# Reordering the tail of a decoder step: gate products, sums and norms after the experts

**Trace summary.** How to read it: one execution, slowest core, us unless ns; L and a number is a source line. 1 busy time by engine, 2 the same in 40 slices (tenths; PEclk the granted TensorE clock), 3 DMA queues, 4 the chain that set the end, 5 groups by cost and what they waited for, 6 DMA issues and landing times.

```text
span 868.1 us, 10808 instructions
## 1 busy us (share of the span) xinstructions
PE 713.3 (82%) x4252; PEld 433.7 (50%) x4252; DVE 277.1 (32%) x467; ACT 184.4 (21%) x280; POOL 101.5 (12%) x161
## 2 busy tenths in 40 slices
PE   6999999999999589998777777777777777772895
PEld 6988899989998223332222222222222222221685
DVE  6455578565432811111010010010100101004874
ACT  6333211223324220000000000000000000004566
POOL 0500000000001122221211112112111121100000
PEclk9999999999999799999999999999999999996898
DMA  9542126522604859999999999999999999994201
GB/s 364 207 154 74 50 78 252 229 111 83 283 2 157 324 208 371 421 424 426 425 426 428 425 426 429 423 427 426 427 426 427 426 425 426 429 422 176 108 26 73
DMA packets 30577, 257.05 MB, mean 296 GB/s; under 512 B 6108, under 2 KB 6668, under 8 KB 16328
## 3 DMA queue, kind: packets, MB, share of 16 engines
q1 hardware_dynamic: 22784, 237.17, 66.2%
q0 software_dynamic: 6896, 17.96, 5.4%
q10 hardware_dynamic: 864, 1.46, 0.4%
HBM read 249.76 MB, written 15.06 MB: 305 GB/s over the span
## 4 chain that ended last, share of the span: by engine, by line
PE 44%; DMA 41%; DVE 4%; issue 2%; ACT 1%; SPq 1%; POOL 0%; ACTq 0%; DVEq 0%; POOLq 0%
DMA arena<-in_w_exp 37%; PE ps L1465 19%; PE ps L1630 11%; PE ps L1742 4%; PE ps L1646 3%; DMA arena<-in_w_ple_gate 2%; PE ps L1584 1%; PE ps L1549 1%; DMA region_m<-in_lt 1%; PE ps L1539 1%; SPq L502 1%; PE ps L1572 1%; PE ps L1718 1%; DVE xh L1336 1%; PE ps L1473 1%
## 5 line engine op out<-in xcount | busy, mean ns | idle before, releaser
L1630 PE MATMUL ps<-arena,region_u 128*64 128x512 f32 x992 | 225.0, 597 | 60.8 <-DMA arena<-in_w_exp 60.0
L1630 PEld LDWEIGHTS ps<-arena,region_u 128*64 128x64 f32 x992 | 69.6, 136 | 214.7 <-issue 137.9
L1293 DVE TENSOR_TENSOR region_u<-region_u,ps 128x256 f32<-128x256 f32 x32 | 13.5, 421 | 406.9 <-ACT region_u L817 406.9
L1465 PE MATMUL ps<-u_hi,w_hi 128*128 128x260 f32 x448 | 129.6, 289 | 11.2 <-DVE w_low L1070 8.5
L1465 PE MATMUL ps<-u_lo,w_hi 128*128 128x260 f32 x448 | 127.2, 284 | 0.0
L1465 PE MATMUL ps<-u_hi,w_low 128*128 128x260 f32 x448 | 127.0, 283 | 0.0
L1646 PE MATMUL ps<-arena,region_u 128*64 128x512 f32 x512 | 116.9, 598 | 10.9 <-DMA arena<-in_w_exp 5.6
L1465 PEld LDWEIGHTS ps<-u_hi,w_hi 128*128 128x128 f32 x448 | 85.0, 190 | 12.5 <-issue 12.2
L1465 PEld LDWEIGHTS ps<-u_hi,w_low 128*128 128x128 f32 x448 | 85.0, 190 | 0.0
L1465 PEld LDWEIGHTS ps<-u_lo,w_hi 128*128 128x128 f32 x448 | 84.9, 190 | 0.2
L628 POOL DMA_INDIRECT y_rows<-region_v,scol x32 | 33.6, 1051 | 379.7 <-ACT region_v L821 379.7
(11 more groups left out here) (270 smaller groups left out, 792.4 us busy)
## 6 DMA issues: line engine op xcount, KB each, us to landing
arena<-in_w_exp SPq DMA_DIRECT2D x94, 2048.0 KB, 25.8
arena<-in_w_in SPq DMA_DIRECT2D x36, 512.0 KB, 3.7
arena<-in_w_ple_gate SPq DMA_DIRECT2D x2, 2048.0 KB, 23.6
region_q<-in_xt SPq DMA_DIRECT2D x4, 520.0 KB, 6.4
region_u<-in_xt SPq DMA_DIRECT2D x2, 1040.0 KB, 6.0
arena<-in_state_ret POOLq DMA_DIRECT2D x2, 1024.0 KB, 8.4
xh<-v_few POOLq DMA_DIRECT2D x1, 2048.0 KB, 9.1
out_ret_s<-arena POOLq DMA_DIRECT2D x2, 1024.0 KB, 4.9
```

Of the source, the lines that this page charges most:

```text
L1293: V.tensor_tensor(hs[b], sg[b], ps[:, 2 + b, 256:512], ALU.mult).then_inc(out_sem, 1)
L1465: last = mm(halves(out)[:, half, :], w[:, k, :], u[:, cols], start=(k == 0 and s == 0), stop=(k == KD - 1 and s == 2))
L1630: last = mm(ps[side * 64:side * 64 + 64, 2 + b, :], xv[:, k // 4, k % 4, :], rows(k % 4 * 2 + side), start=(k == 0), stop=(k == KD - 1))
```

**Timings so far.**

| what | value |
| --- | --- |
| median of 3 runs | 872.09 us (870.98 to 872.34) |
| profiled execution, its own time | 869.94 us |
| profiled execution, span | 868.1 us |
| busy share | PE 82%, DVE 32%, ACT 21%, POOL 12% |
| granted TensorE clock, 782 to 786 us / 790 to 794 | 1.00 / 0.50 |
| granted clock, 805.8 to 809.8 / 809.8 to 810.8 / 810.8 on | 0.50 / 0.85 / 1.00 |
| granted clock, 812.5 to 853.7, 853.7 to 859.4 | 1.00 |
| TensorE idle before 799.54 / before 805.82 | 12.84 / 5.29 us |
| TensorE from 818.18 | transposes 0.88, 48 products 10.96, transposes 0.87, 48 products 10.98 |
| scatter of the last expert's rows, read back | 790.87 to 794.19, 794.27 to 796.79 us |
| sigmoid of pa 4 / pc 4 starts | 853.73 / 859.42 us |
| one ACT table load (4 after 855 us) | 1.28 us |
| reciprocal of the last norm starts | 864.04 us |

**Computes.**

```python
for e in range(N_EXPERTS):
    h = jax.nn.silu(x @ w_gate[e]) * (x @ w_up[e])
    y = y + cw[:, e:e + 1] * (h @ w_down[e])          # two experts per token have cw > 0
...
h = h + hier_moe(rmsnorm(h, g_ffn), ...)
gate = jax.nn.sigmoid(rmsnorm(h, g_ple) @ w_ple_gate)  # 1024 x 1024
h = h + (p @ w_ple_proj) * gate
...
y_prompt = rmsnorm(hp, g_final)
y_sample = rmsnorm(hs, g_final)
```

**Patch.** In TensorE's order the sample rows' gate product moves behind pa 1 and the transposes of turn 2. ScalarE makes all four gate high parts after the last expert's eviction; VectorE makes the sums of turn 1 right after the split of turn 0's copy and gate low part 2 after them, and the sums of turn 2 behind low part 3. `final_root` is cut into a square and a square root, which stand at other places among the sigmoids.

```diff
-TAIL = [("u", 0), ("u", 1), ("pg", 0)]
-for _n in range(1, NT):
+TAIL = [("u", 0), ("u", 1), ("pa", 1), ("u", 2), ("pg", 0), ("pb", 1)]
+for _n in range(2, NT):
     TAIL += [("pa", _n)] + ([("u", _n + 1)] if _n + 1 < NT else []) + [("pb", _n)]
...
 def gates(n):
-    return sum(_job[1] < n for _job in GATES)
+    return max((at + 1 for at, _job in enumerate(GATES) if _job[1] < n), default=0)
...
                     silu(b, e + 1, gu_done, silu_done)
-                    if last and b == 1:
-                        gate_high_part(0)
...
-            for q in range(1, 4):
+            for q in range(4):
                 gate_high_part(q)
...
             high_rows(0)
             gate_root(0)
-            for n in range(NT):
-                if n + 1 < NT:
-                    high_rows(n + 1)
-                sigmoid("pa" if n else "pg", n)
-                if n:
-                    final_root(n - 1)
-                if n + 1 < NT:
-                    gate_root(n + 1)
-                if n:
-                    sigmoid("pb", n)
+            high_rows(1)
+            gate_root(1)
+            sigmoid("pa", 1)
+            sigmoid("pg", 0)
+            high_rows(2)
+            sigmoid("pb", 1)
+            final_square(0)
+            final_sqrt(0)
+            gate_root(2)
+            for n in range(2, NT - 1):
+                sigmoid("pa", n)
+                high_rows(n + 1)
+                sigmoid("pb", n)
+                final_square(n - 1)
+                final_sqrt(n - 1)
+                gate_root(n + 1)
+            sigmoid("pa", NT - 1)
+            final_square(NT - 2)
+            sigmoid("pb", NT - 1)
             last_square(0, "pa").then_inc(part_square, 1)
+            last_square(1, "pb").then_inc(part_square, 1)
             sigmoid("pc", NT - 1)
-            link(nc.scalar.activation(stats[:, 40:41], eps, ACT.Sqrt))
-            last_square(1, "pb").then_inc(part_square, 1)
+            final_sqrt(NT - 2)
             last_root()
...
                 if n == 0:
-                    gate_low_part(2)
-                if more and n != 1:
-                    combine(n + 1, 0)
+                    combine(1, 0)
...
-                if n == 1:
-                    gate_low_part(3)
-                    combine(n + 1, 0)
-                if more:
-                    combine(n + 1, 1)
+                if n == 0:
+                    combine(1, 1)
...
             split_rows(0)
             gate_rstd(0)
-            for n in range(NT):
-                if n + 1 < NT:
-                    split_rows(n + 1)
-                gated("pa" if n else "pg", n)
-                if n:
-                    final_norm(n - 1)
-                if n + 1 < NT:
-                    gate_rstd(n + 1)
-                if n:
-                    gated("pb", n)
+            gate_low_part(2)
+            split_rows(1)
+            gate_rstd(1)
+            gate_low_part(3)
+            combine(2, 0)
+            combine(2, 1)
+            gated("pa", 1)
+            gated("pg", 0)
+            split_rows(2)
+            combine(3, 0)
+            combine(3, 1)
+            gated("pb", 1)
+            final_norm(0)
+            gate_rstd(2)
+            for n in range(2, NT - 1):
+                gated("pa", n)
+                split_rows(n + 1)
+                if n + 2 < NT:
+                    combine(n + 2, 0)
+                    combine(n + 2, 1)
+                gated("pb", n)
+                final_norm(n - 1)
+                gate_rstd(n + 1)
+            gated("pa", NT - 1)
+            gated("pb", NT - 1)
+            gated("pc", NT - 1)
             dve.wait_ge(part_square, 2)
             link(V.tensor_tensor(stats[:, 45:46], stats[:, 42:43], stats[:, 43:44], ALU.add))
             V.tensor_scalar(stats[:, 45:46], stats[:, 45:46], 1.0 / D, EPS, ALU.mult, ALU.add).then_inc(part_sum, 1)
-            gated("pc", NT - 1)
+            final_norm(NT - 2)
             last_norm()
```

More of the change, by code:

```diff
@@ L879, in gate_root, with final_square @@
                                      scale=1.0 / D, bias=eps[0:m, :]).then_inc(hy_root, 1)
-            def final_root(n):
+            def final_square(n):
                 t = TAIL_TILES[n]
@@ L886, in final_root, with final_sqrt @@
                                           accum_out=stats[0:m, t:t + 1]))
+            def final_sqrt(n):
+                t = TAIL_TILES[n]
+                m = TILES[t][1]
                 nc.scalar.activation(stats[0:m, 5 + t:6 + t], stats[0:m, t:t + 1], ACT.Sqrt, scale=1.0 / D,
@@ L1355, in split_rows @@
                 dve.wait_ge(u3_ready, n + 1)
-                more = n + 1 < NT
                 if n == 0:
-                    gate_low_part(2)
-                if more and n != 1:
-                    combine(n + 1, 0)
+                    combine(1, 0)
                 dve.wait_ge(u3_hi_ready, n + 1)
```

**Forecast.** TensorE and its feeds were taken to set the tail, then ScalarE's norms and sigmoids. The last product 4.0 us later, less 1.0 us gained at the end, made 3.0 us slower: 875.0 us, range 872.3 to 877.4.

**After the run.** Slower: a run takes 0.74% more time than it did.

The changed kernel is slower: 878.22 us median (876.35 to 879.2) against 871.54 us (870.82 to 872.34) for the kernel before, a ratio of 1.0074 with a 95% interval of 1.0053 to 1.0095. The profiled execution took 876.35 us, with a span of 874.5 us against 868.1.

A forecast was written before the change was run, and what follows sets the result against it.

The forecast's parts named there:

- The idle time ahead of pa 1: TensorE, tail: with the sample product moved away, it idles until tile 1's split ends, about 808.0 us.
- The stall ahead of pa 2: TensorE stalls 3.4 us because VectorE multiplies the sample gate before splitting tile 2; pa 2 starts near 828.3, not 824.5.
- The time after the last product: Kernel's end: two table reloads of 1.28 us leave ScalarE's chain; about 7.7 us instead of 8.7.
- pa 1 was put at 7.7 us: TensorE, tail: pa 1 starts at half clock, granted 0.50 for some 4 us, so takes about 7.7 us.
- the tail's growth up to the last product: Tail on TensorE: pc 4 ends near 863.4 us, not 859.4, so 4.0 us later.
- From the start of pa 2 to the last product: Tail: the rest takes 34.9 us as before, about 0.2 more for later splits.
- The clock fell a second time: TensorE, in the 3.4 us stall: a second fall of the clock would add about 2 us.
- The sample product at full clock: TensorE, after pa 1 and the transposes: the sample product takes 2.8 us, ending near 819.4.
- The early gain of the sums: Tail's start: eviction, scatter and sums can run 2.7 us sooner, but gate low parts limit the gain to 1.9 us.
- The strongest way to the other side: Pa 1's clock stays up or recovers sooner, scatter's full 2.7 us comes: about 3 us off, 872.0, no change (same: 0.20).

**Why the prediction missed: right way and right gap, too small a loss.**

The prediction said 875.0 us (range 872.3 to 877.4), 3 us slower. The kernel became slower, by 6.7 us, to 878.22. In what follows "pa n" and "pb n" are the gate products of the first and the second half of tile n, 24 products each; the second half of tile 4 is cut into "pb 4" and "pc 4", the last product of all.

**The main cause.** It is the move of the sample rows' gate product from ahead of the first full tile's first half (pa 1) to behind it. With the sample rows alone put back ahead of pa 1 and all else as changed, the kernel took 867.25 us: ratio 0.9949 (0.9934 to 0.9965) to the kernel before, where the changed kernel has 1.0074. From the end of the last expert's product to the end of the span the times are 81.4 us before, 87.1 changed and 78.1 with the sample rows put back. The move's 9.0 us are:

- ahead of pb 1, 4.7 us. Ahead of pa 1 the sample product ran for 4.6 us while VectorE and ScalarE split tile 1, and put pa 1 off by only 0.4 us. Moved, it leaves TensorE idle for 4.16 us, pa 1 runs partly at the low clock (6.9 us for 5.6), and the product takes another 3.6 us: 4.16 + 1.3 + 3.6 less 4.6 is 4.5 of the 4.7. (pb 1 starts 28.4 us after the last expert's product with the rows put back, at 814.57, and 33.1 us after it in the changed kernel, at 820.46.)
- from there to the end of pa 2, 4.9 us: a gap of 3.24 us, a slow start of pa 2 worth some 1.4 us, and a few tenths of spread.
- from there to the end it gives back 0.6 us. With the rows put back TensorE has two small gaps, of 0.25 us ahead of pa 3 and 0.27 ahead of pa 4, and in the changed kernel one, of 0.34; that is 0.2 of it, and the rest was not traced.

**What went as predicted.** The idle time ahead of pa 1 was forecast at 4.2 us and is 4.16; pa 1 was to start 4.4 us earlier and started 4.1 earlier. The stall ahead of pa 2, 3.4 us by the sum of copies, sigmoid, gated steps and split, measured 3.24.

**Right in number, not in cause.** The time after the last product was to fall from 8.7 us to 7.7 because two table loads leave ScalarE's chain. It is 8.0 (866.5 to 874.5), but one load stands behind the last product in both kernels (859.91 before, 867.01 changed). The trace shows another reason: VectorE's gated steps for the last columns no longer wait for the square of pb 4, and begin 0.5 us after the last sigmoid instead of 2.8. No run separates this. Luck helped elsewhere too: pa 1 was put at 7.7 us and took 7.1 in the chain of waits, which hid 0.6 us of the terms below.

**The step that failed: the tail's growth up to the last product, sized at 4.0 us and measured at 6.4.** From the start of pa 2 to the last product it had 35.1 us, "as before" at full clock, and 37.0 were measured (829.51 to 866.49). Two costs were too small and one gain was too large:

- The clock fell a second time. The prediction named this as a possible extra 2 us and left it out of the sum ("The rest is 34.9 us as before"). The trace shows 1.00 before the 3.2 us gap and 0.50 in the 2.5 us after it, and pa 2 took 6.9 us. With 13 products that no result uses in the gap, the clock stayed at 1.00 and pa 2 took 5.5 us, so the fall cost 1.4 us.
- The sample product at full clock was put at 2.8 us. No row is named for that; the 24 products that the trace before has from 810.8 to 811.8 us would make 2.7 for all 64. It took 3.6, in a stretch granted 1.00. Why it does not keep the faster rate was not looked for.
- The early gain of the sums was put at 1.9 us and was 1.4. The last expert's eviction did move ahead by 2.6 us, close to the forecast 2.7 (from 2.8 us after the product to 0.1), but its scatter then took 4.51 us instead of 3.31. The gate low parts, which were to be the limit, ended 0.85 us before the sums could start; the read back of the scattered rows was the limit.

The rest of the miss is 0.3 us at the end and the 0.7 us by which the profiled spans differ ahead of the tail, where no cause was found.

The stall of the changed kernel was priced as one wait, VectorE's order. It is more than that. With tile 2's split put ahead of the sample rows' gated steps, the kernel still took 876.15 us (1.0053): the gap left pa 2, and one of 2.52 us appeared ahead of pa 3, because the sample rows' work now delayed the reciprocal, the sigmoid of pa 2 and with them the next split. With that work cut to 8 columns, the rest of the sample rows' output left unfinished, the gaps of pa 2 and pa 3 went away (873.05 us, 1.0019). So between the sample product and tile 3's split VectorE and ScalarE have no room for 8 rows' sigmoid, gated steps and norm. Such a step costs by its columns and not by its rows here: the norm's step on VectorE took 1.27 us on 8x1024 and 1.28 on 128x1024.

The strongest way to the other side was a clock that stays up for pa 1, with the whole gain of the earlier scatter. Neither came: from its start to the next transposes pa 1 took 6.9 us in the changed kernel and up to 8.3 in the other traces that had the idle time ahead of it. Nine products that no result uses, put in the idle time ahead of it, brought pa 1 to 5.6 us. The kernel was then at 1.0048 (1.0031 to 1.0065), still slower than before, in an interval that overlaps the changed kernel's.

Two statements of the Trainium skill, from the page "TensorE: Matmul & The Clock Gate", bear on this. Its section "Wait — 56ns, not 53.3ns?" gives 426.7 ns from one 512-column product to the next on the cold array and 215.7 on the warm one; the changed kernel's trace has 0.43 us at the granted clock of 0.50 (809.59 to 810.02), which agrees, and 0.23 at 1.00 (812.27 to 812.50), slightly more. Its section "What's actually happening" says that the number of cold products varies from run to run; the 6.9 to 8.3 us that the same 24 products took in four kernels, alike up to them, agree.

**What to carry to other kernels.**

A small independent product belongs in the wait that nothing else can fill: ahead of the first tile's product it cost 0.4 us, and behind it its 3.6 us, a slow restart of TensorE and all of its elementwise follow-up came on the path. Price a moved job with its followers on the other engines, by columns and not by rows, and against the slack of each engine per tile; if a small reorder only moves the gap to the next tile, it is the engines' load in that stretch and not one position in an engine's order. A gap of three microseconds on TensorE is to be priced with the slow products behind it, here another 1.4 us.

**What the runs showed that I had not expected.**

- The rest of the change is a gain that the move hid: sums ahead of gate low part 2, the late high part and the norms' order together, with the sample rows left in place, made 867.25 us, 0.5% under the kernel before. How much each of them brings was not separated, but the early part shows as 3.6 us less to tile 1's transposes and the late part as 0.7 us less after pc 4.
- The granted clock was down after a gap of only 3.2 us, at the start of pa 2, and after one of 2.52 us ahead of pa 3 with tile 2's split put first: 1.00 before each, 0.50 in some 2.5 us behind each.
- The same scatter of the last expert's rows took 3.31 us to land in the kernel before and 4.51 in the changed one, issued 1.4 us after ScalarE's eviction began in both; in five more kernels that evict as early it took 4.45 to 4.52. The early sums wait for its landing, so an earlier start is not all gain. What slowed it was not tried.
